# Feed-forward stage: four tiles side by side at its beginning, sums of squares ahead of the last input, first convolution tap on ScalarE

**Profile.** The page is one execution under the profiler, slowest core; times in us unless marked ns, Lnnn a source line. Parts: engine busy times, 40 slices in busy tenths (PEclk is TensorE's granted clock), DMA queues, the critical chain, the costliest instruction groups (busy, mean ns, idle before and its releaser), DMA issues.

```text
span 2261.9 us, 33258 instructions
## 1 busy us (share of the span) xinstructions
PE 2190.5 (97%) x10948; PEld 1763.8 (78%) x10948; DVE 1124.9 (50%) x1532; ACT 913.5 (40%) x1597; POOL 1072.0 (47%) x787
## 2 busy tenths in 40 slices
PE   8999999999999999999999999999999887999996
PEld 6788888888888887777788788878788666878885
DVE  6842234444442262555426722338576457888513
ACT  4243344344343443444333344344545543333322
POOL 5654444444544444444345654435323334555553
PEclk9999999999999999999999999999999889999998
DMA  4233322323233322121132333333210022323332
GB/s 138 93 102 100 95 93 93 102 93 101 94 95 100 98 93 93 59 64 57 42 99 84 95 101 98 97 95 103 75 58 2 1 75 65 94 92 95 100 111 94
DMA packets 53647, 194.33 MB, mean 86 GB/s; under 512 B 6080, under 2 KB 6336, under 8 KB 53568
## 3 DMA queue, kind: packets, MB, share of 16 engines
q1 hardware_dynamic: 52560, 191.13, 26.6%
q10 hardware_dynamic: 1008, 2.14, 0.3%
HBM read 191.14 MB, written 2.10 MB: 85 GB/s over the span
## 4 chain that ended last, share of the span: by engine, by line
PE 48%; issue 31%; POOL 17%; DVE 2%; ACT 1%; POOLq 1%; ACTq 0%; DVEq 0%
POOL w_lo L598 17%; PE proj L669 11%; PE proj L671 11%; PE proj L670 11%; PE aux L803 2%; PE proj L828 2%; PE proj L757 1%; PE proj L759 1%; PE proj L758 1%; PE aux L806 1%; PE aux L814 1%; PE proj L926 1%; PE aux L926 1%; PE proj L1056 0%; DVE cy L2002 0%
## 5 line engine op out<-in xcount | busy, mean ns | idle before, releaser
L598 POOL TENSOR_TENSOR w_lo<-w_stage,w_hi 128x512 fp32r<-128x512 f32 x716 | 993.3, 1396 | 1025.2 <-ACT w_hi L1275 1024.5
L1275 ACT ACTIVATE w_hi<-w_stage 128x512 fp32r<-128x512 f32 x716 | 438.1, 627 | 787.5 <-PE proj L671 713.4
L669 PE MATMUL proj<-xh,w_hi 128*128 128x512 f32 x1696 | 670.2, 395 | 13.7 <-POOL w_lo L598 13.7
L670 PE MATMUL proj<-xl,w_hi 128*128 128x512 f32 x1696 | 661.3, 390 | 0.0
L671 PE MATMUL proj<-xh,w_lo 128*128 128x512 f32 x1696 | 661.2, 390 | 0.0
L669 PEld LDWEIGHTS proj<-xh,w_hi 128*128 128x128 f32 x1696 | 319.0, 188 | 95.6 <-POOL w_lo L598 25.8
L670 PEld LDWEIGHTS proj<-xl,w_hi 128*128 128x128 f32 x1696 | 319.2, 188 | 67.1 <-issue 2.4
L671 PEld LDWEIGHTS proj<-xh,w_lo 128*128 128x128 f32 x1696 | 318.9, 188 | 66.9
L669 PE MATMUL proj<-act_h,w_hi 128*128 128x512 f32 (+1 forms) x840 | 327.3, 390 | 0.4 <-POOL w_lo L598 0.4
L670 PE MATMUL proj<-act_l,w_hi 128*128 128x512 f32 (+1 forms) x840 | 327.0, 389 | 0.0
L671 PE MATMUL proj<-act_h,w_lo 128*128 128x512 f32 (+1 forms) x840 | 327.0, 389 | 0.0
(11 more groups left out here) (336 smaller groups left out, 2327.6 us busy)
## 6 DMA issues: line engine op xcount, KB each, us to landing
w_stage<-stream SPq DMA_DIRECT2D x358, 512.0 KB, 3.5
out<-x_res SPq DMA_DIRECT2D x4, 512.0 KB, 2.6
x_res<-x SPq DMA_DIRECT2D x2, 512.0 KB, 8.2
consts_sb<-consts ACTq DMA_DIRECT2D x1, 640.0 KB, 3.9
x_res<-x ACTq DMA_DIRECT2D x1, 512.0 KB, 7.1
x_res<-x SPq DMA_DIRECT2D x1, 256.0 KB, 3.2
x_res<-x ACTq DMA_DIRECT2D x1, 256.0 KB, 4.8
pos_i<-pos ACTq DMA_DIRECT2D x1, 256.0 KB, 2.6
```

The lines of the kernel that those rows point to most:

```text
L598: pool.tensor_tensor(w_lo[:, at, :], w_stage[:, at, :], w_hi[:, at, :].bitcast(F32), ALU.subtract).then_inc(stage_free, 1)
L669: pe.matmul(o, w_hi[:, slot, cols], hi, start=(b == 0), stop=False)
L670: pe.matmul(o, w_hi[:, slot, cols], lo, start=False, stop=False)
L1275: act.activation(w_hi[:, u % RING, :], w_stage[:, u % RING, :], ACT.Copy).then_inc(hi_done, 1)
```

**Old kernel.**

| what | value |
|---|---|
| median of three runs | 2255.41 us |
| profiled execution, its own time | 2263.71 us |
| its span | 2261.9 us |
| mean granted TensorE clock | 0.984 |
| busy: PE, DVE, ACT, POOL | 97%, 50%, 40%, 47% |
| feed-forward stage, first matmul to end of span | 1856.79 to 2261.9 us |

**Task.**

```python
D_FF, FFN_CONV = 2816, 3

def causal_depthwise_conv_2(x, w):
    K = w.shape[0]
    xp = jnp.pad(x, ((0, 0), (K - 1, 0), (0, 0)))
    y = xp[:, 0:S] * w[0]
    for i in range(1, K):
        y = y + xp[:, i:i + S] * w[i]
    return y

def conv_glu_ffn(h, w_up, conv_w, conv_b, w_down):
    u = causal_depthwise_conv_2(h @ w_up, conv_w) + conv_b
    gate, up = jnp.split(u, 2, axis=-1)
    return (jax.nn.gelu(gate, approximate=True) * up) @ w_down

...
x = x + rms_norm_2(mix, mix_post_norm[l])
h = rms_norm_2(x, ffn_pre_norm[l])
x = x + rms_norm_2(conv_glu_ffn(h, ...), ffn_post_norm[l])
```

**Patch.**

`together` takes the number of tiles as an argument, and the feed-forward stage has four instead of three, with its first 32 weight blocks packed in that order. With four tiles, `stats` stands ahead of the last block of x instead of behind all tiles. The first tap with the bias moves from VectorE (`tensor_scalar`) to ScalarE (`activation` with Identity, scale and bias). VectorE takes the gate tile and the up tile from their banks together, before the taps. ScalarE splits four weight units ahead of the first gate instead of two, and afterwards two ahead of each gate and two ahead of each product, instead of four ahead of the gate; the last two products have fewer.

```diff
-GROUPED = ("pool0", "mixer", "ffn")
+FFN_TOGETHER = 4
+GROUPED = {"pool0": TOGETHER, "mixer": TOGETHER, "ffn": FFN_TOGETHER}
...
-                together(of_x, lambda k: pe.wait_ge(xl_done, 8 * x_norms[0] + k + 1), DT)
-                stats()
+                together(of_x, lambda k: pe.wait_ge(xl_done, 8 * x_norms[0] + k + 1), DT, side_by_side[0])
...
-                products(tile.n % BANKS, 8, of_x)
+                for t in range(4 - max(side_by_side[0], TOGETHER)):
+                    products(tile.n % BANKS, 8, of_x)
...
-            def together(tiles_of, first_wait, ks):
-
-                pe.wait_ge(taken, tile.now(TOGETHER))
+            def together(tiles_of, first_wait, ks, n):
+
+                pe.wait_ge(taken, tile.now(n))
                 for k in range(ks):
+                    if k == ks - 1 and n == BANKS:
+                        stats()
                     first_wait(k)
                     hi, lo = tiles_of(k)
-                    for t in range(TOGETHER):
-                        b = k * TOGETHER + t
+                    for t in range(n):
+                        b = k * n + t
...
-                tile.up(TOGETHER)
+                tile.up(n)
+                if n < BANKS:
+                    stats()
...
-                    def gated(f, units=4):
-                        his(units)
-                        tile.up(2)
+                    def gated(f, ahead_of_gate=2, ahead_of_product=2):
+                        his(ahead_of_gate)
+                        for t, at in enumerate((f, f + FT)):
+                            act.wait_ge(taken, tile.up() + BANKS)
+                            act.activation(yg[:, t, :], gpad[:, t, 0:S], ACT.Identity, bias=par("ffn_conv_b", at),
+                                           scale=par("ffn_conv_w", at)).then_inc(tap_done, 1)
                         act.wait_ge(gate_done, gates.up())
                         act.activation(yg[:, 0, :], yg[:, 0, :], ACT.Gelu_apprx_tanh).then_inc(silu_done, 1)
                         silus.up()
+                        his(ahead_of_product)
                         operand(f, prod_done, prods.up())
 
-                    gated(0, 2)
-                    gated(1, 2)
-                    with Rolled(act, FT // 2 - 1, {unit: 8, tile: 4, gates: 2, silus: 2, prods: 2}) as i:
+                    gated(0, 4)
+                    gated(1)
+                    with Rolled(act, FT // 2 - 2, {unit: 8, tile: 4, gates: 2, silus: 2, prods: 2}) as i:
                         for t in range(2):
                             gated(i * 2 + (2 + t))
+                    gated(FT - 2, 2, 0)
+                    gated(FT - 1, 0, 0)
                     out_tiles_of_y(6)
...
-                    dve.wait_ge(slot_free, unit.now() + RING + TOGETHER * 2)
+                    dve.wait_ge(slot_free, unit.now() + RING + GROUPED[ph] * 2)
...
-                    def conv3(t, f):
-
-                        take(dve.tensor_tensor(gpad[:, t, 2:2 + S], bank(2), rstd[:, :], ALU.mult))
-                        link(dve.tensor_scalar(yg[:, t, :], gpad[:, t, 0:S], par("ffn_conv_w", f),
-                                               par("ffn_conv_b", f), ALU.mult, ALU.add))
+                    def other_taps(t, f):
+
+                        dve.wait_ge(tap_done, taps.up())
                         link(dve.scalar_tensor_tensor(yg[:, t, :], gpad[:, t, 1:1 + S], par("ffn_conv_w", f + 2 * FT),
                                                       yg[:, t, :], ALU.mult, ALU.add))
                         return dve.scalar_tensor_tensor(yg[:, t, :], gpad[:, t, 2:2 + S],
                                                         par("ffn_conv_w", f + 4 * FT), yg[:, t, :], ALU.mult, ALU.add)
...
                         for t in range(2):
                             f = i * 2 + t
-                            conv3(0, f).then_inc(gate_done, 1)
-                            gates.up()
+                            for of in range(2):
+                                take(dve.tensor_tensor(gpad[:, of, 2:2 + S], bank(2), rstd[:, :], ALU.mult))
                             if t:
                                 rest(i * 2)
-                            link(conv3(1, f + FT))
+                            other_taps(0, f).then_inc(gate_done, 1)
+                            gates.up()
+                            link(other_taps(1, f + FT))
                             dve.wait_ge(silu_done, silus.up())
                             dve.tensor_tensor(prod[:, :], yg[:, 0, :], yg[:, 1, :], ALU.mult).then_inc(prod_done, 1)
                             dve.wait_ge(prod_done, prods.up())
```

More of the change, by code:

```diff
@@ L414, in program @@
         gate_done = sem("gate_done")
+        tap_done = sem("tap_done")
         x_done = sem("x_done")
@@ L713, in _ @@
             x_norms = [-1 if phases[0] == "final" else 0]
-            side_by_side = [phases[0] in GROUPED]
+            side_by_side = [GROUPED.get(phases[0], 0)]
             two_sums = [False]
@@ L1254, in _ @@
                     x_norms[0] += 1
-                    side_by_side[0] = phases[n + 1] in GROUPED
+                    side_by_side[0] = GROUPED.get(phases[n + 1], 0)
                     two_sums[0] = two_norms(n)
@@ L2284, in conv3 @@
                                                         par("ffn_conv_w", f + 4 * FT), yg[:, t, :], ALU.mult, ALU.add)
-                    with Rolled(dve, FT // 2, {unit: 8, tile: 4, gates: 2, silus: 2, prods: 2, als: 2, step: 10}) as i:
+                    taps = Count()
+                    with Rolled(dve, FT // 2, {unit: 8, tile: 4, gates: 2, silus: 2, prods: 2, als: 2, step: 6, taps: 4}) as i:
                         for t in range(2):
                             f = i * 2 + t
-                            conv3(0, f).then_inc(gate_done, 1)
-                            gates.up()
+                            for of in range(2):
+                                take(dve.tensor_tensor(gpad[:, of, 2:2 + S], bank(2), rstd[:, :], ALU.mult))
                             if t:
                                 rest(i * 2)
-                            link(conv3(1, f + FT))
+                            other_taps(0, f).then_inc(gate_done, 1)
+                            gates.up()
+                            link(other_taps(1, f + FT))
                             dve.wait_ge(silu_done, silus.up())
@@ L2407, in weight_blocks @@
     if phase in GROUPED:
-        out[:TOGETHER * DT] = [out[i * DT + k] for k in range(DT) for i in range(TOGETHER)]
+        n = GROUPED[phase]
+        out[:n * DT] = [out[i * DT + k] for k in range(DT) for i in range(n)]
     return out
```

**Predicted.** TensorE sets the end but is starved at the feed-forward start, and VectorE paces the loop. About 10 us, 2.7 us and up to 6.5 us make 19 at best, 16 expected: 2239 us, 2231 to 2250.

**Outcome.** The edit hardly moved the run time (-0.39%).

| | before | after |
|---|---|---|
| median of 20 runs | 2260.01 us (2253.58 to 2267.94) | 2254.02 us (2244.12 to 2260.4) |
| ratio to before | 1 | 0.9961, 95% interval 0.9947 to 0.9976 |
| span of the profiled execution | 2261.9 us | 2255.0 us |
| stage: first matmul to end of span | 405.11 us | 395.22 us |
| of it, first matmul to first output matmul | 263.23 us | 246.18 us |

By the ratio the change makes the kernel 0.39% faster, 8.8 us of 2260 (5.4 to 12.0 us by its interval); the two medians lie 5.99 us apart.

The account below looks back on a forecast made before the run.

Parts of the forecast that it names:

- The beginning, 10 us up to the seventh tile: Start of the feed-forward stage: filled x waits and earlier weight splits gain about 10 us up to the seventh tile.
- the fourth tile was to bring 4 us: Start of the feed-forward stage: a fourth tile's 24 matmuls fall into TensorE's waits, about 4 us earlier.
- The slow matmuls behind the old wait, 2.7 us: Behind the second weight wait: thirteen matmuls at about 0.43 us instead of 0.227; 2.7 us to gain.
- The loop, forecast to give "up to 6.5 us": Loop paced by VectorE, 22.48 us against TensorE's 21.8; taps moved to ScalarE give up to 6.5 us over nine and a half iterations.
- The waits of the two sides on one another, taken off as 3 us in the loop: ScalarE's taps follow two weight units whose slots TensorE must free; more mutual waits, so 16 us expected, 19 at best.
- The strongest way to a slower kernel: Late ScalarE taps: a product takes 12.4 us instead of 11.24, 22 cost 26 us, giving 2268 us; slower: 0.07.
- a sum of 19.2 less 3 us: Gains at the beginning, slow matmuls and loop: together 19 us at best, 16 expected because the sides wait more often.
- the forecast of 2239: Whole kernel: predicted time 2239 us, range 2231 to 2250; faster by over 0.5% given 0.71.

**Why the gain was about half of what was forecast.**

The main cause: the change brings TensorE to the first output tile 17.05 us earlier (263.23 to 246.18 us after the stage's first matmul), and there it loses 7.06 us (the output matmuls take 126.67 us instead of 119.61), because ScalarE and VectorE run about one up tile further behind TensorE than before. With two weight units fewer split ahead from the first product on, and nothing else, the loss is gone: the output matmuls take 119.92 us, the feed-forward stage 388.04 us instead of 395.22 (405.11 before the change), and the ratio to the kernel before is 0.9909 (0.9883 to 0.9936) instead of 0.9961 (0.9947 to 0.9976).

The mechanism is a queue, a ring and a consumer. The ring has four weight units. ScalarE takes its work in program order, and with six units in the first product's turn where the kernel before had two, each later gate's taps stand behind a unit whose slot TensorE frees only two tiles after the gate's own tiles. TensorE sees nothing of it in the loop, as its weights are always ready. But the lag of a tile stays to the end, and at the first output tile it is laid bare: behind four prepared units TensorE needs one that is split behind the last product. That product came 12.3 us after the first output matmul instead of 7.4; the wait was 4.70 us, and the matmuls at the slow clock behind it (granted 0.50) brought the loss to 7.06. The Trainium skill, Perfetto Trace Analysis, Tensor Engine Instruction, says that ScalarE, VectorE and GpSimd are strict FIFOs; the trace agrees: units whose slots were free from 2108.7 us on were split at 2119.56, behind the last product.

Point by point:

- The beginning, 10 us up to the seventh tile: right. From the stage's first matmul to the start of that tile it was 49.27 us (1906.06 less 1856.79), and is 39.46 (1899.24 less 1859.78).
- How that was divided was wrong: the fourth tile was to bring 4 us. With three tiles and all else of the change the up tiles took 248.31 us instead of 246.18, so it brings 2.1, since four tiles also bring the wait of 1.85 us ahead of the fifth. The tap has no share in it: with the tap back on VectorE and all else of the change, the seventh tile began as early as with the change (39.44 against 39.46 us, from the starts of matmuls). So the rest, nearly 8 us, comes of the new order of the splits, together with both tiles being taken at once, which was not tried apart.
- The slow matmuls behind the old wait, 2.7 us: right; those of the seventh tile are gone.
- The loop, forecast to give "up to 6.5 us": 4.4 (17.05 less 10 and 2.7). The pace of 22.48 us an iteration was VectorE's from the beginning, but it stopped TensorE only when the slack was used up: the first of six waits of 0.4 us came 151 us into the stage. The direction was right: with the tap back on VectorE the up tiles took 9.9 us more, and the kernel was no faster than before the change (ratio 1.0008).
- The waits of the two sides on one another, taken off as 3 us in the loop: this is the step that failed. There is none in the loop, and the order was priced for the taps' delay there, not for the lag it leaves at the end. No term of the sum stood for the passage from the up tiles to the output tiles, where TensorE, no longer held up, runs into work still queued behind the slower engines. That term was put at nothing and measured 7.06 us. So of a sum of 19.2 less 3 us, the runs gave 17.05 less 7.06.
- The strongest way to a slower kernel, taps so late that a product takes 12.4 us: it did not come about; a product takes 10.9 us (21.71/2). But it named the right place, ScalarE's taps behind units that TensorE must free.
- The base was too low too: three runs gave 2255.41 us before the change, twenty 2260.01, and 4.6 us of the 15 between the forecast of 2239 and the measured 2254.02 are that. The other 10 are gain that did not come: the two medians lie 5.99 us apart instead of 16.

Two other ways to mend the loss point the same way. Splitting the missing units around the last two products took away the weight wait and left one of 2.08 us for the operand, the stage at 392.07 us. Putting the taps ahead of the two units, with as many units in each product's turn, left the last product 11.7 us behind and the stage at 394.66 us. Taking both tiles from their banks together was not tried by itself. But it is kept where two units fewer are split ahead, and there the last product came 7.8 us behind the first output matmul, against 7.4 before the change, so with that order of the splits it adds little to the lag.

**What to carry to other kernels.**

When an engine is relieved, follow the work to the next change of stage: what paced the loop before may be queued behind it there, and the gain of the loop is then paid back as one wait. In an in-order queue over a ring, preparing further ahead than the consumer needs binds the whole queue to the consumer's progress; prepare as few units ahead as keep the consumer from waiting. The sign is an engine that waits for the bottleneck engine before each preparing instruction, while work that others wait for stands behind it.

**What the runs showed of the hardware.**

A short wait may cost more than itself, in clock. The 4.70 us at the first output tile were followed by matmuls 0.43 us apart for 4.8 us (granted clock 0.50), and the place cost 7.06 us in all. A wait of only 2.08 us, with units split around the last products, was followed by matmuls 0.43 us apart from 2120.44 to 2123.43. The length of the wait alone did not decide it: before the change 3.23 us passed without such a stretch and 3.95 us did not, and with three tiles side by side the same 4.70 us were followed by a slow stretch of 3.2 us instead of 4.8.

VectorE's product of two tiles took 0.69 us in every case before the change and a median of 1.58 us after it, as it now falls beside GpSimd's subtraction for the weights: of 14 products between 1950 and 2105 us, none lay beside one before the change, and all 14 did after it. The division on the way out of a bank kept its 0.69 us, beside such a subtraction or not (VectorE, groups by form from 1950 us on, mean ns):

```profile
L2308 DVE TENSOR_TENSOR prod<-yg 128x512 f32<-128x512 f32 x16 | 23.5, 1468 | 2.0
L2301 DVE TENSOR_TENSOR gpad<-proj,rstd 128x512 f32<-128x512 f32 x32 | 22.1, 692 | 7.8 <-DVE act_l L1840 4.0 <-DVE gpad L2301 1.9
```

The Trainium skill, SBUF — State Buffer, Who interferes with whom, says that a VectorE instruction with two inputs in SBUF contends with a GpSimd instruction that reads SBUF, and one with at most one, outside the modes that use two ports, does not; the trace agrees in both rows. So where an instruction is moved in time decides its price: each tap that left VectorE saved 0.72 us, and each product that came beside GpSimd took 0.9 us more. Others moved out of its way: from 1950 us on the second tap fell from 1.15 us on average to 0.89, the third from 1.15 to 0.75, and the subtraction `act_l` from 1.24 to 0.72.
